# Sample stage of a hybrid layer: read-out from the loaded state, key masks made earlier by other engines, and the first output product ahead of the sample values

### Which function is being tuned?

```python
# gla_run with t = 1: one chunk of one token (b_last = b, so k * exp(b_last - b) = k)
o_inter = einsum('nhid,nhde->nhie', q * exp(b), s)          # read-out of the old state
attn    = einsum('nhid,nhjd,nhijd->nhij', q, k, decay)      # q.k, decay = 1 for i = j
o       = o_inter + einsum('nhij,nhje->nhie', attn, v)
s_new   = exp(b_last)[..., None] * s + einsum('nhjd,nhje->nhde', k, v)

def swa_sample(q, k, v, cache_k, cache_v, rel_bias, sinks):
    kk = concat([cache_k, k], axis=1); vv = concat([cache_v, v], axis=1)
    scores = einsum('nqkgd,nckd->nkgqc', qg, kk) * HEAD_DIM ** -0.5 + rel_bias_for(dist)
    p = sink_softmax(scores, mask, sinks)
    o = einsum('nkgqc,nckd->nqkgd', p, vv)
    return o, kk[:, -wb:], vv[:, -wb:]          # the shifted windows are outputs too

merged = sigmoid(gate_a) * gla_output(o_g) + sigmoid(gate_b) * o_a
h1 = layer_norm(ALPHA * h + merged @ w_out)     # for prompt and sample rows, then the mixture of experts
```

### Which lines change?

- The read-out takes the state as it was loaded. The query mask is multiplied by the decay `gse` for that, and the missing term is q.k times the value: GpSimd multiplies q and k, TensorE sums it with a matmul against ones, and VectorE adds it when it reads the result from PSUM (`qks` times the value row).
- GpSimd makes the query masks during the last prompt block; ScalarE, not VectorE, copies the transposed keys out of PSUM.
- The groups go in the order 3, 0, 1, 2. State 3 is loaded during the last group, 0 and 1 after it, 2 behind the wait for the last prompt outputs. Each has its own semaphore. The stores of the new key and value are issued ahead of that wait.
- The splitting of two pieces of `w_out` (`out_low`) moves between the state updates. The first output product and the second block's transposes move ahead of the transposed probabilities, and the first block's transposes ahead of the scores. The loads of the first two merged blocks are issued ahead of the copies into `obuf_dram`.

```diff
@@ -397,13 +399,16 @@
     act_s, dve_s, pool_s = sem("act_s"), sem("dve_s"), sem("pool_s")
 
     s_pe = sem("s_pe")
-    S_KT8, S_OUTER, S_OG, S_KT, S_SC, S_TR, S_PT, S_PV, S_OT = 1, 2, 10, 11, 19, 20, 21, 22, 23
+    S_KT8, S_OUTER, S_KT, S_SC, S_TR, S_PT, S_PV, S_OT = 1, 2, 10, 18, 19, 20, 21, 22
+    s_og = sem("s_og")
+    s_kc = sem("s_kc")
+    ORD = (3, 0, 1, 2)
     s_dve = sem("s_dve")
-    S_KNEW, S_AQ, S_KM, S_STATE, S_SSQ, S_ST, S_NMX, S_PROB, S_PTC, S_OTC, S_OTREAD, S_MERGED = (
-        1, 2, (3, 4, 7, 10), (5, 8, 11, 13), 16, 17, 18, 19, 20, 21, 22, 23)
+    S_KM, S_STATE, S_SSQ, S_ST, S_NMX, S_PROB, S_PTC, S_OTC, S_OTREAD, S_MERGED = (
+        (1, 2, 6, 9), (4, 7, 10, 12), 15, 16, 17, 18, 19, 20, 21, 22)
     s_qm = sem("s_qm")
     d_g, d_O, d_pre, d_route = (sem(n) for n in ("d_g", "d_O", "d_pre", "d_route"))
-    s_in = sem("s_in")
+    s_in = [sem(f"s_in{g}") for g in range(G)]
     s_shift = sem("s_shift")
     s_new = sem("s_new")
     s_win = sem("s_win")
...
@@ -678,6 +683,9 @@
             sp.dma_start(raw[:, 4 + c % 2].rearrange("p (k n) -> p k n", k=2),
                          wout[:, 2 * c:2 * c + 2, :]).then_inc(w_raw[4 + c % 2], 16)
 
+        def state_load(g):
+            sp.dma_start(st[:, g], A["state_gla"][0, :, g].rearrange("n k e -> k n e")).then_inc(s_in[g], 16)
+
         sp.wait_ge(n_acc, len(units))
         for k in range(3):
             sp.wait_ge(n_sto[k], 16 * (len(stores) // 3))
...
@@ -700,6 +708,8 @@
                     wide_load(g + 1, 1 if b == 2 else 3)
                 if g + 1 == G and b in (2, 3):
                     wout_load(b - 2)
+                if g + 1 == G and b == 5:
+                    state_load(ORD[0])
             if g + 1 < G:
                 nd_load(g + 1, 0, (g + 1) % 2, n0 + 9)
                 sp.wait_ge(b_bs, upto(n0 + 8))
...
@@ -715,13 +725,14 @@
                      stash_dram.rearrange("n g c e -> n (g c e)")).then_inc(c_rin, 16)
         sp.dma_start(aqo[:].rearrange("d g c n -> d (g c n)"), asq[HD:P].rearrange("d g c n -> d (g c n)")).then_inc(c_rin, 16)
 
-        def state_load(g):
-            sp.dma_start(st[:, g], A["state_gla"][0, :, g].rearrange("n k e -> k n e")).then_inc(s_in, 16)
-
-        state_load(0)
-        state_load(1)
+        state_load(ORD[1])
+        state_load(ORD[2])
+        sp.wait_ge(s_kc, 2)
+        sp.dma_start(R["swa_k_sample"][0, :, WIN - 1], knew[:]).then_inc(s_new, 16)
+        sp.dma_start(R["swa_v_sample"][0, :, WIN - 1], sva[:]).then_inc(s_new, 16)
         wout_load(2)
         stageB_done(sp)
+        state_load(ORD[3])
 
         def mg_load(k, s):
 
...
@@ -729,12 +740,6 @@
                 sp.wait_ge(t_T, upto(NB + k - 2))
             sp.dma_start(mg[s][:], mg_dram[ds((k + 1) % NB, 1)].rearrange("o p n -> p (o n)")).then_inc(h_in[s], 16)
 
-        state_load(2)
-        state_load(3)
-
-        sp.wait_ge(s_dve, S_KNEW)
-        sp.dma_start(R["swa_k_sample"][0, :, WIN - 1], knew[:]).then_inc(s_new, 16)
-        sp.dma_start(R["swa_v_sample"][0, :, WIN - 1], sva[:]).then_inc(s_new, 16)
         sp.wait_ge(s_new, 32)
         sp.wait_ge(s_shift, 32)
         for n in range(NS):
@@ -753,11 +758,11 @@
         sp.dma_start(wr[:, :, 4:], A["w_router_expert"][0].rearrange("(k p) n -> p k n", p=P)).then_inc(o_small, 16)
         sp.dma_start(br[:, 0:4], A["b_router_group"][0:1, :].to_broadcast([P, 4])).then_inc(o_small, 16)
         sp.dma_start(br[:, 4:], A["b_router_expert"][0:1, :].to_broadcast([P, NE])).then_inc(o_small, 16)
+        for k in range(2):
+            mg_load(k, k)
         for a in range(2):
             sp.dma_start(obuf_dram[(NE + a * NB) * P:(NE + (a + 1) * NB) * P, :],
                          h_dram.rearrange("b p n -> (b p) n")).then_inc(s_out, 16)
-        for k in range(2):
-            mg_load(k, k)
         def blk(k):
             return (k + 1) % NB if isinstance(k, int) else k + 1
 
...
@@ -928,6 +933,16 @@
                     pool.tensor_copy(asq[:, g], nd[s][:, 2:4, 0:NS])
                     pool.tensor_copy(ska[:, g], ka[s][0:HD, 0:NS])
                     pool.tensor_copy(sva[:, g], va[s][0:NS, :]).then_inc(b_stg, 1)
+                if isinstance(n, int) and n == G * NB - 1:
+                    pool.wait_ge(b_gg, upto(n))
+                    pool.memset(qm[:], 0.0).then_inc(s_qm, 1)
+                    pool.wait_ge(s_qm, 1)
+                    pool.wait_ge(b_eq, upto(n - 8))
+                    pool.wait_ge(b_kk, upto(n - 8))
+                    for k in range(G):
+                        pool.tensor_tensor(qm[:].rearrange("p g n m -> p g (n m)")[:, k, 0:NS * NS:NS + 1],
+                                           gsq[:, k], gse[:, k], ALU.mult)
+                    pool.tensor_tensor(qk[:], gsq[:], gsk[:], ALU.mult).then_inc(s_qm, 1)
                 wait_apart(pool, b_rr, upto(n))
                 if first:
                     pool.wait_ge(b_rg, upto(n - 1))
...
@@ -966,7 +981,6 @@
         pool.iota(ioti[:, P:P + 1], [[0, 1]], base=0, channel_multiplier=1).then_inc(pool_s, 1)
         pool.iota(toki[:], [[P, NB]], base=0, channel_multiplier=1).then_inc(pool_s, 1)
         pool.iota(etab[:, 0:NE], [[1, NE]], base=0, channel_multiplier=0).then_inc(pool_s, 1)
-        pool.memset(qm[:], 0.0).then_inc(s_qm, 1)
         pool.wait_ge(o_small, 96)
 
         def o_first(b, s):
...
@@ -1233,6 +1247,10 @@
             step(n0 + 8, s0_, (n0 + 9) // 2, False, (2,))
 
 
+        act.wait_ge(s_pe, S_KT8)
+        act.copy(kt8[:].rearrange("n g k -> n (g k)"), PS[0:NS, 4]).then_inc(s_kc, 1)
+        act.copy(knew[:].rearrange("n g d -> n (g d)"), PS[0:NS, 5, 0:G * HD]).then_inc(s_kc, 1)
+        act.copy(qks[:].rearrange("n g m -> n (g m)"), PS[0:NS, 2, 0:G * NS]).then_inc(s_kc, 1)
         stageB_done(act)
         out_high(2)
         out_high(3)
@@ -1241,6 +1259,13 @@
         for a in range(8):
             act.wait_ge(s_pe, S_KT + a)
             act.copy(KT[:].rearrange("p g n k -> p (g n k)")[:, a * 512:(a + 1) * 512], PS[0:HD, 6 + a % 2]).then_inc(act_s, 1)
+        def o_high(b, s):
+            act.wait_ge(t_T, upto(NB + b))
+            act.wait_ge(o_z, upto(b - 2))
+            act.copy(mT_hi[s][:], PS[:, 0:2].rearrange("p a n -> p (a n)")).then_inc(t_hi, 1)
+
+        act.wait_ge(s_pe, S_SC)
+        o_high(0, 0)
         act.wait_ge(s_dve, S_NMX)
         act.activation(sS2[:], sS2[:], ACT.Exp, bias=sm8[:, 1:2], accum_out=sm8[:, 3:4]).then_inc(act_s, 1)
         act.activation(sm8[:, 4:5], sm8[:, 2:3], ACT.Exp).then_inc(act_s, 1)
@@ -1250,13 +1275,6 @@
         act.activation(s8[:, 2], s8[:, 1], ACT.Exp, scale=-0.5).then_inc(act_s, 1)
 
 
-        act.wait_ge(s_pe, S_PV)
-
-        def o_high(b, s):
-            act.wait_ge(t_T, upto(NB + b))
-            act.wait_ge(o_z, upto(b - 2))
-            act.copy(mT_hi[s][:], PS[:, 0:2].rearrange("p a n -> p (a n)")).then_inc(t_hi, 1)
-
         def o_copy(b):
             act.wait_ge(u_T, upto(b))
             act.wait_ge(o_rl, upto(b - 1))
...
@@ -1637,48 +1654,44 @@
 
             ins.then_inc(s, 1)
 
-        dve.wait_ge(s_pe, S_KT8)
-        link(dve.tensor_copy(kt8[:].rearrange("n g k -> n (g k)"), PS[0:NS, 0]))
-        mark(dve.tensor_copy(knew[:].rearrange("n g d -> n (g d)"), PS[0:NS, 1, 0:G * HD]), s_dve)
-        dve.wait_ge(s_qm, 1)
-
-        for g in range(G):
-            last = dve.tensor_copy(qm[:].rearrange("p g n m -> p g (n m)")[:, g, 0:NS * NS:NS + 1], gsq[:, g])
-        mark(last, s_qm)
-
+        def key_masks(i):
+            if i >= 2:
+                dve.wait_ge(s_pe, S_OUTER + 2 * (i - 2) + 1)
+            mark(dve.tensor_tensor(km[i % 2][:], kt8[:, ORD[i]:ORD[i] + 1, :].to_broadcast([NS, NS, P]),
+                                   ident[0:NS, 0:NS].rearrange("t (n o) -> t n o", o=1).to_broadcast([NS, NS, P]),
+                                   ALU.mult), s_dve)
+
+        dve.wait_ge(s_kc, 1)
+        key_masks(0)
+        key_masks(1)
         dve.wait_ge(c_rin, 64)
         for half, src in enumerate((asq[0:HD], aqo[:])):
             for c in range(2):
                 last = dve.tensor_copy(aq4[:, :, :, 2 * c + half], src[:, :, c, :])
         mark(last, s_dve)
-
-        def key_masks(g):
-            if g >= 2:
-                dve.wait_ge(s_pe, S_OUTER + 2 * (g - 2) + 1)
-            mark(dve.tensor_tensor(km[g % 2][:], kt8[:, g:g + 1, :].to_broadcast([NS, NS, P]),
-                                   ident[0:NS, 0:NS].rearrange("t (n o) -> t n o", o=1).to_broadcast([NS, NS, P]),
-                                   ALU.mult), s_dve)
-
-        key_masks(0)
-        key_masks(1)
-        dve.wait_ge(s_in, 16 * G)
-        for g in range(G):
+        for i, g in enumerate(ORD):
+            dve.wait_ge(s_in[g], 16)
             for half in range(2):
-                dve.wait_ge(s_pe, S_OUTER + 2 * g + half)
+                dve.wait_ge(s_pe, S_OUTER + 2 * i + half)
                 for n in range(4 * half, 4 * half + 4):
```

(121 more changed lines are left out.)

### What does the profiler show before the change?

One profiled execution on the slowest core, in us unless ns is written; L12 is line 12 of the kernel. 1 busy time (PEld: TensorE's weight loads), 2 busy tenths in 40 slices (PEclk: granted clock), 3 DMA queues, 4 the chain that ended last, 5 costly groups with the idle time before them and its releaser, 6 DMA issues.

```text
span 1903.4 us, 28811 instructions
## 1 busy us (share of the span) xinstructions
PE 1737.1 (91%) x9022; PEld 1465.8 (77%) x9022; DVE 1220.4 (64%) x1695; ACT 883.4 (46%) x1446; POOL 307.3 (16%) x386
## 2 busy tenths in 40 slices
PE   4899999899899999999978999379999999999955
PEld 4889999788788778878856887258888888888832
DVE  6411110577777777777753433868988988888817
ACT  4322221344445434434411122248788787777723
POOL 3200000122322232232210111010010010010025
PEclk9899999899999999999977999579999999999978
DMA  6379521434333343433359335289999999999854
GB/s 208 105 239 287 172 73 47 147 103 136 121 126 126 112 144 104 147 112 123 118 178 309 106 108 201 100 292 399 415 415 409 417 413 410 416 414 410 326 210 190
DMA packets 183312, 422.90 MB, mean 222 GB/s; under 512 B 24976, under 2 KB 123168, under 8 KB 158424
## 3 DMA queue, kind: packets, MB, share of 16 engines
q1 hardware_dynamic: 129776, 321.93, 45.9%
q0 software_dynamic: 20048, 69.06, 10.2%
q10 hardware_dynamic: 33408, 30.94, 4.6%
HBM read 354.83 MB, written 78.55 MB: 228 GB/s over the span
## 4 chain that ended last, share of the span: by engine, by line
PE 79%; issue 6%; DVE 6%; DMA 4%; SPq 3%; POOL 2%; ACT 1%; POOLq 0%; DVEq 0%; ACTq 0%
PE PS L1947 18%; PE PS L1948 18%; PE PS L1949 18%; PE PS L1987 3%; PE PS L1989 3%; PE PS L1988 3%; PE PS L2245 2%; SPq L630 2%; PE PS L2045 2%; PE PS L2090 1%; PE PS L2089 1%; DMA hT_hl<-hl_dram 1%; PE PS L2126 1%; PE PS L2071 1%; PE PS L2119 1%
## 5 line engine op out<-in xcount | busy, mean ns | idle before, releaser
L1816 DVE TENSOR_TENSOR wm_lo<-raw,wm_hi 128x2048 fp32r<-128x2048 f32 x192 | 434.3, 2290 | 71.4 <-ACT wm_hi L1305 66.6
L1305 ACT CAST wm_hi<-raw 128x2048 fp32r<-128x2048 f32 x192 | 363.3, 1911 | 75.4 <-PE PS L1949 46.0
L1947 PE MATMUL PS<-w_hi,hT_hl 128*128 128x512 f32 (+1 forms) x584 | 232.9, 399 | 13.6 <-DMA hT_hl<-hl_dram 7.0
L1948 PE MATMUL PS<-w_lo,hT_hl 128*128 128x512 f32 (+1 forms) x584 | 226.9, 389 | 0.0
L1949 PE MATMUL PS<-w_hi,hT_hl 128*128 128x512 f32 (+1 forms) x584 | 226.7, 388 | 0.0
L1947 PE MATMUL PS<-wm_hi,xT_hi 128*128 128x512 f32 x512 | 204.1, 399 | 2.9 <-DVE xT_lo L1878 2.9
L1949 PE MATMUL PS<-wm_hi,xT_lo 128*128 128x512 f32 x512 | 201.2, 393 | 0.0
L1948 PE MATMUL PS<-wm_lo,xT_hi 128*128 128x512 f32 x512 | 201.0, 392 | 0.0
L1987 PE MATMUL PS<-xa_hi,wn 128*128 128x384 f32 x480 | 162.7, 339 | 0.7 <-ACT ev L1068 0.4
L1988 PE MATMUL PS<-xa_lo,wn 128*128 128x384 f32 x480 | 161.8, 337 | 0.0
L1989 PE MATMUL PS<-xa_hi,wn 128*128 128x384 f32 x480 | 161.7, 337 | 0.0
(11 more groups left out here) (340 smaller groups left out, 3404.1 us busy)
## 6 DMA issues: line engine op xcount, KB each, us to landing
raw<-in_w_gate SPq DMA_DIRECT2D x64, 1024.0 KB, 6.9
raw<-in_w_up SPq DMA_DIRECT2D x64, 1024.0 KB, 7.4
raw<-in_w_down SPq DMA_DIRECT2D x64, 1024.0 KB, 8.4
hT_hl<-hl_dram POOLq DMA_DIRECT2D x70, 512.0 KB, 5.2
braw<-in_w_in SPq DMA_DIRECT2D x16, 1024.0 KB, 6.2
obuf_dram<-yb ACTq DMA_DIRECT2D x32, 512.0 KB, 8.3
nd_dram<-ev ACTq DMA_DIRECT2D x72, 192.0 KB, 2.0
nd<-nd_dram SPq DMA_DIRECT2D x36, 384.0 KB, 3.5
```

Of the source, the lines that this page charges most:

```text
L1305: act.copy(wm_hi[:, j], raw[:, j]).then_inc(m_hi[j // 4], 1)
L1816: dve.tensor_tensor(wm_lo[:, j], raw[:, j], BF(wm_hi[:, j]), ALU.subtract).then_inc(m_lo[j // 4], 1)
L1947: pe.matmul(out, x_hi, w_hi_, start=start, stop=False)
L1948: pe.matmul(out, x_hi, w_lo_, start=False, stop=False)
```

### What were the times without the change?

| what | number |
|---|---|
| median of three runs | 1905.07 us (1899.54 to 1909.24) |
| the profiled execution's own time, and its span | 1905.31 us, 1903.4 us |
| TensorE busy, share of the span | 1737.1 us, 91% |
| VectorE, ScalarE, GpSimd busy | 64%, 46%, 16% |
| the chain that ended last, TensorE's share | 79% |
| last matmul of the prompt groups, first work of the sample stage | 966.91 us, 967.11 us |
| `out_swa_v_prompt`, the last prompt output, landed | 977.6 us |
| last two states issued, landed | 977.61 us, 985.8 us |

### What was predicted before the run?

TensorE bounds the sample stage where data let it: read-outs from 968.5 us, window transposes about 1000, scores to 1018, merge at 1045, second output product near 1052.5 instead of 1065.8. Gain 13 us, so 1892 us, range 1882 to 1901.

### Did it help?

The kernel needs nearly the same time, 0.46% less.

The changed kernel takes 1897.97 us against 1909.72 us (medians of 20 runs each; the three runs known before gave 1905.07). The ratio is 0.9954, with a 95% interval of 0.9941 to 0.9967: about 8.8 us less, between 6 and 11. One of the 20 runs before took 4746.88 us and counts as slow; the ratio is of the fast runs alone, and it is what the text goes by, though the two medians lie further apart (11.75 us). The profiled execution took 1897.01 us, with a span of 1895.5 us.

The account below looks back on a forecast made before the run.

Parts of the forecast that it names:

- the end of the sum: Whole kernel: second output product starts near 1052.5 us, was 1065.8; gain 13 us, the rest runs as before.
- the second product: Sample stage: the second output product starts near 1052.5 us, where it was at 1065.8.
- the early state load: Head of the sample stage: state 3 comes early, so read-outs can start at 968.5 us; no cost named.
- the start of the window transposes: Sample stage: read-outs and outer products take 28.8 us, with waits to about 1000; transposes some 18 us forward from 1018.4.
- The prediction's sum: TensorE's sample stage: successive times from read-outs at 968.5 us to the second output product near 1052.5; gain 13 us.
- a hidden wait: Ahead of the second output product: a hidden chain, third block's load queued behind the merged sample row's store.
- The wait for the third block's load: Before the second output product: store 1.8 us before the load is issued, load about 4 more, its transposes 1.
- its sentence on the other side: Load wait drops clock; both products mostly at 0.50, 8 us lost; late state costs 5; unchanged 1905 us, same 0.25.
- The first product: Sample stage, ahead of the value product: first output product, 48 matmuls, starts near 1020.5 us and takes 15 us.
- The merge: Sample stage, behind the output transposes: merge of the sample row takes 2.4 us, ending at 1045.
- The steps named behind the merge: From 1045 us to the second output product: store 1.8 us, load about 4, transposes 1.

### Why was the prediction right in direction and too large in size?

**What was forecast.** A gain of 13 us, to 1892 us (range 1882 to 1901), with a chance of 0.70 on faster and 0.25 on the same. The measured time of 1897.97 us lies in the range, but the gain by the ratio is 0.46% (8.8 us, between 6 and 11), two thirds of the forecast. The step that failed is the end of the sum, that outside the stage and from the second output product on all runs as before: the second product took 1.8 us more, at the lower clock, and the early state load cost 1.1 us in the prompt part, both put at nothing. A further 1.6 us were missing at the start of the window transposes.

**The main cause of the gain is that TensorE starts the sample stage at once.** Before, it idled 11.22 us after the key transposes, waiting for masks that VectorE made late, its clock fell to 0.50, and two groups of outer products ran at 7.16 us instead of 3.65. After, GpSimd has the query masks ready, the read-outs need only these and the loaded states, and they fill the time until the key masks are there. The forecast took 18 us from this; 16.8 were measured at the window transposes. VectorE was not late by itself: in the kernel before it stood 4.18 us waiting for GpSimd, which cleared the mask tile only behind its last prompt stores, and it had been free for the masks since 973.1 us:

```profile
977.25 0.39 DVE L1646 COPY qm<-gsq 128x8 f32<-128x8 f32 x4 [4.18 <-POOL qm L969]
```

With the masks and the q.k product made late again, and the read-out still from the loaded state, the kernel took 1910.97 us against 1906.38 before (ratio 1.0028), and the window transposes stood at 50.8 us after the key transposes, where they were at 51.2 before any change and at 34.4 with it. So reading out the state ahead of the update was worth 0.4 us without the early start; it pays because it gives TensorE work that is ready early. The other half, early masks with the old read-out, was not run. In the changed kernel the first outer products, which need the key masks, start 8.05 us after the first key transpose, where it was 12.14 before; so an estimate from these two traces is that early masks alone would bring that start forward by some 4 us.

**The output product ahead of the values gives back 4 to 5 us, as long as the third block's load is queued behind the merged row.** The prediction's sum held this (its terms make 52.5 us from the window transposes to the second product, against 47.4 before; 51.9 and 47.7 were measured), but it never set the two beside each other, and so took as a hidden wait what was the price of one part of the change. With that product alone put back behind the values, the stretch took 47.0 us, the 8.17 us wait was 0.23 and the kernel took 1892.6 us, a ratio of 0.9938 against the change's 0.9954. The product had been the cover under which VectorE merged the sample row and the row was stored. With the product left ahead and only the load issued early the stretch took 47.9 us, and VectorE read the second product out at the same 94.4 us after the first key transpose as with the product put back (99.7 in the changed kernel). So neither the order nor the queue is the cause alone: undoing one of them is enough.

**The wait for the third block's load: its price right, and a second wait behind it.** The forecast put it down to the queue: the load is issued only after the merged row's store. The store took 1.8 us and the load 3.35, where 1.8 and about 4 had been reckoned. But with the load alone issued early the wait only shrank from 8.17 to 4.22 us, and was then for VectorE (1895.26 us, ratio 0.995). That second wait is for the four steps of the merge, which VectorE does before the low half of the second block.

**The terms that were missed** explain the difference between 13 and 8.8 us, as far as it can be told:
- The clock in the second product. It fell to 0.50 at the end of the value product (0.58 over 1045 to 1050 us) and stayed there over the 8.17 us of idle time, and the first nine matmuls behind it started 0.43 us apart where it is 0.23 at the full clock: 1.8 us. With the load issued early the idle time was 4.22 us and the second product 1.2 us shorter. The prediction had this only in its sentence on the other side.
- The early state load, which the prediction took as free: 1.1 us in the prompt part. Without it the distance between the 32nd and the 33rd prompt block went from 17.96 back to 16.86 us, as before the change (16.87). The page "DMA: Bandwidth & Descriptors" of the Trainium skill, section "Issuing engines are not separate DMA queues", says that transfers run on the same 16 engines and interleave, whichever engine started them; the trace agrees: TensorE waited 0.90 us for a projection input that GpSimd issued, behind a state load issued by SyncE.
- The start of the window transposes: 1.6 us of the 18.4 that the sum holds (1018.4 less 1000). It took all read-outs and outer products at full clock, with 2.7 us on top for waits. The third group of read-outs took 5.30 us instead of 3.62, and the last group of outer products 6.42 instead of 3.72.

The sum as it stands gives 13.3 us (1065.8 less 1052.5). Less 1.6 and 1.8, and with 0.9 added because the stretch from the window transposes to the second product grew by 4.2 us and not by 5.1, that is 10.8; the stage shows 10.9. Less the 1.1 us of the load that makes 9.8, inside the measured 6 to 11. In the prompt part of the traces the changed kernel and the four altered ones, that with the late load too, also show 1.8 to 2.2 us more between the 28th and the 29th block than the kernel before. With one trace of that kernel this can't be told from scatter, and stays open; if it is real, 9.8 becomes about 8, still inside.

**Where errors cancelled.** The first product was put at 15 us and took 12.6; it was put to start 53.4 us after the key transposes and started after 56.5, as the window transposes began 1.5 us later than reckoned and the second block's transposes, 1.6 us just ahead of it, were not in the sum. The merge was reckoned at 2.4 us behind the output transposes, and ended 2.9 behind them. The steps named behind the merge add up to 1051.8 us, and the sum says 1052.5, so 0.7 us have no name. The second product was forecast at 85.4 us and began at 86.3: that near hit is partly luck.

### What carries over to other kernels?

Look first at the idle time at the head of a stage, and ask which of its work needs the least: a term split off so that a product can run on data already loaded is worth the wait it fills, no more. Before work is moved forward to hide one latency, list what it hides where it stands; here it hid 8 us of merge, store and load, and was moved to hide 3 us of softmax, 2.58 us of which came back as a wait for its own first block's low half. Or free what it hid from its place in the queue: that gave back as much. And when a trace shows one releaser of a wait, look for the next one behind it before reckoning what its removal is worth.

### What did the runs show of the hardware that was not expected?

**The clock fell while TensorE was busy.** Rows by stretch of 5 us, the changed kernel (TensorE's busy time first, the granted clock third from the end):

```profile
980.00:985.00 5.00, 5.00 (x22) 3.27 (x21) 3.44 (x11) 0.09 (x1) 3.68 (x9) 0.94 0.24 77
985.00:990.00 5.00, 5.00 (x17) 1.88 (x16) 3.49 (x5) 3.61 (x2) 0.00 (x0) 0.72 0.80 246
...
995.00:1000.00 5.00, 5.00 (x24) 3.38 (x23) 4.44 (x5) 0.00 (x0) 0.00 (x0) 1.00 0.69 220
1000.00:1005.00 5.00, 4.82 (x15) 3.61 (x14) 3.04 (x9) 0.00 (x0) 0.00 (x0) 0.64 0.72 118
1005.00:1010.00 5.00, 5.00 (x19) 3.23 (x19) 3.66 (x11) 1.30 (x3) 0.00 (x0) 0.50 1.16 480
```

and the kernel before:

```profile
990.00:995.00 5.00, 5.00 (x13) 3.32 (x12) 2.00 (x6) 0.00 (x0) 0.00 (x0) 0.50 0.88 278
995.00:1000.00 5.00, 5.00 (x15) 1.69 (x14) 2.60 (x5) 0.00 (x0) 0.00 (x0) 0.58 0.58 141
1000.00:1005.00 5.00, 5.00 (x24) 3.30 (x23) 2.42 (x6) 0.00 (x0) 0.00 (x0) 1.00 0.92 238
```

After, it went from 1.00 to 0.50 (2.4 to 1.2 GHz) during two groups of 8-row outer products in a row, with 0.18 us of idle time between them, and cost the second group 2.7 us; the kernels with the masks late, the load early, the product back and the state late all show a fall in their last two groups. Two groups in a row are not needed for it. The clock had fallen once before, at about 984.4 us (the first two rows), as a single group of outer products between read-outs ended, and the read-outs behind it took 5.30 us instead of 3.62. With the load early and with the masks late that is so too (5.31 us each), with the product back the clock fell within that group of outer products (5.00 us), and with state 3 loaded late it did not fall there at all (3.62). Before the change, two groups of outer products ran at 0.50 from 979.25 to 994.8 us, and the clock was still at 0.50 for most of the first group of read-outs, which took 5.83 us; it was back at 1.00 from 1000 us. The page "TensorE: Matmul & The Clock Gate" of the Trainium skill, section "What's actually happening", says that the default state is the throttled one and that activity releases it; the idle 8.17 us at 0.50 agree with that, and the busy stretches here do not: before the change TensorE was busy for all 5.00 us from 990 to 995 us, behind another group of outer products at 0.50, and the clock stayed at 0.50. Why it fell in the busy stretch was not tried by a run of its own.

**GpSimd slowed when VectorE made the key masks beside it.** The changed kernel, timeline of GpSimd and then of VectorE:

```profile
977.59 1.70 POOL L956 TENSOR_TENSOR oa<-oa,Rt 128x256 f32<-128x256 f32 x1 [1.27 <-DVE oa L1630]
979.41 1.53 POOL L959 TENSOR_TENSOR mgo<-yg,oa 128x256 f32<-128x256 f32 x1
```

```profile
977.49 2.87 DVE L1660 TENSOR_TENSOR km<-kt,ident 8x1024 f32<-8x1024 f32 x2
```

The two GpSimd steps took 0.72 us each in the kernel before and with the masks made late, and VectorE's two masks 2.34 and 2.35 us, when they did not meet. The last prompt outputs were issued 1.8 us later for it, and state 2 with them, which no wait of TensorE shows. The page "SBUF — State Buffer" of the Trainium skill, section "SBUF: two separate sides", says that VectorE and GpSimd share a port pair that is locked for a whole instruction, by a VectorE operation with two SBUF inputs among others; the trace agrees in the pair that met, VectorE's masks with two inputs and GpSimd's sum, and here both sides took longer.
